# Two weight blocks in one transfer with rows of 16 KB, and a ring of ten places taken two at a time

**Profiler page.** One profiled execution on the slowest core, in us unless ns is written; L12 is line 12 of the kernel. 1 busy time (PEld: TensorE's weight loads), 2 busy tenths in 40 slices (PEclk: granted clock), 3 DMA queues, 4 the chain that ended last, 5 costly groups with the idle time before them and its releaser, 6 DMA issues.

```text
span 448.4 us, 7195 instructions; the slowest of 8 cores (446.7 to 448.4 us)
## 1 busy us (share of the span) xinstructions
PE 368.2 (82%) x2321; PEld 268.4 (60%) x2321; DVE 296.4 (66%) x413; ACT 242.2 (54%) x300; POOL 35.3 (8%) x90
## 2 busy tenths in 40 slices
PE   1474999985965999989999866957967999998992
PEld 0132679753634776768776444643836878877781
DVE  0426678773517678777896544854769788888864
ACT  1104573662305688686873434514426887877852
POOL 8620108300000000000000000000000000000000
PEclk9985999998766999999999959977897999999998
DMA  7999999999999999999999999999999999999961
GB/s 195 318 332 318 350 329 337 329 323 324 338 338 337 334 338 332 344 327 340 329 343 336 344 336 345 336 328 328 330 340 342 337 342 338 343 329 327 341 238 49
DMA packets 20845, 144.18 MB, mean 322 GB/s; under 512 B 2381, under 2 KB 2637, under 8 KB 3785
## 3 DMA queue, kind: packets, MB, share of 16 engines
q1 hardware_dynamic: 20442, 142.82, 95.1%
q0 software_dynamic: 224, 0.66, 0.4%
q10 hardware_dynamic: 144, 0.26, 0.2%
HBM read 142.54 MB, written 1.18 MB: 321 GB/s over the span
## 4 chain that ended last, share of the span: by engine, by line
DMA 49%; PE 31%; DVE 10%; issue 4%; ACT 3%; SPq 1%; DVEq 0%; ACTq 0%
DMA raw<-in_stream 49%; PE psum L606 18%; DVE w_lo L1028 5%; PE psum L529 3%; PE psum L697 3%; ACT w_hi L809 2%; PE psum L621 1%; PE psum L516 1%; DVE h_lo L1122 1%; SPq L381 1%; PE psum L543 1%; PE psum L779 1%; PE psum L504 1%; DVE ft_lo L1122 1%; PE psum L558 0%
## 5 line engine op out<-in xcount | busy, mean ns | idle before, releaser
L1028 DVE TENSOR_TENSOR w_lo<-raw,w_hi 128x1024 fp32r<-128x1024 f32 x172 | 202.8, 1221 | 65.8 <-ACT w_hi L809 62.4
L809 ACT ACTIVATE w_hi<-raw 128x1024 fp32r<-128x1024 f32 x172 | 174.2, 1053 | 102.6 <-DMA raw<-in_stream 83.1
L606 PE MATMUL psum<-w_hi,h_hi 128*128 128x512 f32 x248 | 104.2, 420 | 35.5 <-DVE w_lo L1028 35.3
L606 PE MATMUL psum<-w_lo,h_hi 128*128 128x512 f32 x248 | 101.2, 408 | 0.0
L606 PE MATMUL psum<-w_hi,h_lo 128*128 128x512 f32 x248 | 100.7, 406 | 0.0
L606 PEld LDWEIGHTS psum<-w_hi,h_hi 128*128 128x128 f32 x248 | 49.3, 199 | 56.4 <-issue 46.4
L529 PE MATMUL psum<-raw,cT 128*32 128x256 f32 x720 | 54.7, 448 | 25.0 <-DMA raw<-in_stream 25.0
L606 PEld LDWEIGHTS psum<-w_hi,h_lo 128*128 128x128 f32 x248 | 49.1, 198 | 11.1
L606 PEld LDWEIGHTS psum<-w_lo,h_hi 128*128 128x128 f32 x248 | 49.3, 199 | 9.5
L529 PEld LDWEIGHTS psum<-raw,cT 128*32 128x32 f32 x720 | 23.9, 123 | 51.9 <-issue 43.5
L606 PE MATMUL psum<-w_hi,ft_hi 128*128 128x512 f32 x96 | 38.9, 405 | 5.6 <-DVE w_lo L1028 5.6
(11 more groups left out here) (137 smaller groups left out, 262.1 us busy)
## 6 DMA issues: line engine op xcount, KB each, us to landing
raw<-in_stream SPq DMA_DIRECT2D x133, 1024.0 KB, 29.8
raw<-in_stream SPq DMA_DIRECT2D x2, 512.0 KB, 28.2
x<-in_x SPq DMA_DIRECT2D x1, 512.0 KB, 9.1
ws_t<-in_ws_t SPq DMA_DIRECT2D x1, 512.0 KB, 27.9
w_pool<-in_w_pool SPq DMA_DIRECT2D x1, 256.0 KB, 23.1
out_y<-xn SPq DMA_DIRECT2D x1, 256.0 KB, 2.5
out_y<-xn ACTq DMA_DIRECT2D x1, 256.0 KB, 2.7
slot<-in_slot SPq DMA_DIRECT2D x1, 197.0 KB, 33.8
```

Of the source, the lines that this page charges most:

```text
L606: mm = nc.tensor.matmul(out[:, b, :], act[a][:, k0 + kk, :], w[c][:, piece * BANK:(piece + 1) * BANK], start=(first and kk == 0 and i == 0 ...
L809: sc.activation(w_hi[:, (2 * s + half) % HALVES, :], raw[:, n % RING, half * D:(half + 1) * D], ACT.Copy)\
L1028: dv.tensor_tensor(w_lo[:, buf, :], raw[:, n % RING, half * D:(half + 1) * D], w_hi[:, buf, :].bitcast(F32), ALU.subtract).then_inc(lo_rea ...
```

**Starting point.**

| | before |
|---|---|
| median of 3 runs | 446.49 us |
| the profiled execution, its own time | 449.92 us |
| its span, slowest core | 448.4 us (all cores 446.7 to 448.4) |
| granted TensorE clock, mean of the span | 0.923 on the slowest core (0.914 to 0.927) |
| busy: TensorE, VectorE, ScalarE, GpSimd | 82%, 66%, 54%, 8% |
| DMA packets, bytes, mean rate | 20845, 144.18 MB, 322 GB/s |
| the chain that ended last | DMA 49%, TensorE 31%, VectorE 10%, issue 4%, ScalarE 3% |

**Reference program.**

```python
def trunk(x, c, conv_hist, pool_hist, pos0, ...):
    for l in range(DEPTH):                                   # DEPTH = 2, D_MODEL = 1024, D_FF = 4096
        sh1, sc1, gt1, sh2, sc2, gt2 = adaln(c, w_ada[l], b_ada[l])      # w_ada[l]: 1024 x 6144
        h = rmsnorm(x, g_mix[l]) * (1 + sc1) + sh1
        if l % 2 == 0:
            out, ch, ph = even_mixer(h, ..., w_in_ab[i], ..., w_out_ab[i])
        else:
            out, vrows = odd_mixer(h, w_in_c[j], ..., w_out_c[j])
        x = x + gt1 * out
        h = rmsnorm(x, g_ffn[l]) * (1 + sc2) + sh2
        f = jnp.square(jax.nn.relu(h @ w_ffn1[l])) @ w_ffn2[l]
        x = x + gt2 * f
    return rmsnorm(x, g_final), ...
```

**Change tried.** Blocks 10 to 129 are transferred in pairs: one `dma_start` of 2 MB into two neighbouring places, from an input array in which the two blocks of a pair lie side by side, so that each row is one piece of 16 KB. Blocks 0 to 9 and 130 to 135 are still transferred singly. The ring has 10 places. A pair is issued when the places of both its blocks are free, and both blocks count as landed when the whole pair has.

```diff
-PITCH = BLOCK + 64
+PITCH = 2 * BLOCK + 64
-RING = 11
+RING = 10
+JOINED = range(RING, 13 * RING)
...
         def raw_landed(eng, n):
-            eng.wait_ge(raw_full[n % RING], 16 * (n // RING + 1))
+            if n in JOINED:
+                eng.wait_ge(raw_full[n % RING // 2 * 2], 16 * (n // RING + 1))
+            elif n % 2:
+
+                eng.wait_ge(raw_full[n % RING], 16 if n < RING else 32)
+            else:
+                eng.wait_ge(raw_full[n % RING], 16 * (n // RING + 1))
...
                 for n in range(lo, hi):
+                    if n in JOINED and n % 2:
+                        continue
                     slot_free(n)
-                    sp.dma_start(raw[:, n % RING, :], I["stream"][n, :, 0:BLOCK]).then_inc(raw_full[n % RING], 16)
+                    if n in JOINED:
+                        slot_free(n + 1)
+                        sp.dma_start(raw[:, n % RING:n % RING + 2, :], I["stream"][n // 2, :, 0:2 * BLOCK])\
+                          .then_inc(raw_full[n % RING], 16)
+                    else:
+                        sp.dma_start(raw[:, n % RING, :], I["stream"][n // 2, :, n % 2 * BLOCK:(n % 2 + 1) * BLOCK])\
+                          .then_inc(raw_full[n % RING], 16)
...
-            stream(RING, RING + 3)
+            stream(RING, RING + 4)
...
-            stream(RING + 3, 2 * RING)
+            stream(RING + 4, 2 * RING)
...
-    ins = {"stream": [len(ORDER), P, PITCH], ...
+    ins = {"stream": [len(ORDER) // 2, P, PITCH], ...
```

More of the change, by code:

```diff
@@ L405, in _ @@
                 cols = slice(half * D, (half + 1) * D)
-                sp.dma_start(raw[:, n % RING, cols], I["stream"][n, :, cols]).then_inc(landed, 16)
+                sp.dma_start(raw[:, n % RING, cols], I["stream"][n // 2, :, n % 2 * BLOCK + half * D:n % 2 * BLOCK + (half + 1) * D]).then_inc(landed, 16)
             sp.wait_ge(out_ready[0], 1)
@@ L1381, in build_program @@
     nc = bass.Bass("TRN2", target_bir_lowering=False)
-    ins = {"stream": [len(ORDER), P, PITCH], "early": [P, E_ALL], "x": [P, D], "x_halo": [HALO, D], "slot": [P, C_ALL],
+    ins = {"stream": [len(ORDER) // 2, P, PITCH], "early": [P, E_ALL], "x": [P, D], "x_halo": [HALO, D], "slot": [P, C_ALL],
            "rows": [1, 3, D], "hist": [LOADED, D],
@@ L1467 @@
     f32 = np.float32
-    stream = np.zeros((len(ORDER), P, PITCH), f32)
+    stream = np.zeros((len(ORDER) // 2, P, PITCH), f32)
     for n, name in enumerate(ORDER):
-        stream[n, :, 0:BLOCK] = weight_block(w, name)
+        stream[n // 2, :, n % 2 * BLOCK:(n % 2 + 1) * BLOCK] = weight_block(w, name)
     b_ada = w["b_ada"].reshape(2, NMOD, D)
```

**Estimate beforehand.** The prediction took the path of the weights as the bound: 25 ns saved per packet gave 12 us of stream, of which about half, 6 us, came off 446.5, for about 440 us; range 428 to 451 in 8 of 10 cases.

**After the run.** Run time stayed within half a per cent, up by 0.41%.

| | before | after |
|---|---|---|
| median, runs of one chip | 446.62 us (445.38 to 447.57, 7 runs) | 448.21 us (447.74 to 450.78, 7 runs) |
| ratio | | 1.0041, 95% interval 1.0025 to 1.0057 |
| profiled execution, its own time | 449.92 us | 447.78 us |
| its span | 448.4 us | 446.1 us |
| DMA packets | 20845 | 12205 |

The changed kernel is 0.4% slower. In some executions the cores of one die run some per cent slower; the ratios leave these out, the medians in us don't, which moves none of them by more than 0.4 us. (One count ahead of the prediction has to be put right: the stream has 134 blocks, so the singles at its end are 130 to 133.)

The account below looks back on a forecast made before the run.

Parts of the forecast that it names:

- The stream bounds the kernel: Path of the weights, 60 to 400 us: DMA engines busy 99 to 100% at 329 to 336 GB/s, TensorE close behind.
- A packet has a fixed part of 80 ns, at least 25 of it gained: Weight packets, blocks joined: perhaps 80 ns fixed per packet; an estimated 25 ns saved, 12 us of stream.
- The price of a 4 KB packet, 240 ns: Window 60 to 100 us: about 60 us of engine time left to 240 packets of about 4 KB and small ones.
- A pair's first block is seen 3.1 us later: Landing of joined blocks: first block seen 3.1 us later, set against the queue's 23.6 to 30.9 us of transfers.
- the depth of the queue: Weight queue: holds 23.6 us, later 30.9; one place fewer and issue by pairs take 3 to 6 us; longest wait 14.6.
- TensorE keeps half of a faster stream: TensorE's near-full stretches: about half of the 12 us stream gain kept, so 6 us come off 446.5.
- The strongest way to the other side, a queue that runs dry: Rate stays 336 GB/s; queue dry for 2 us at two or three stage changes, ending at 451 us; slower overall 0.28.

Follow-up runs that it names:

- the second profile of before: The kernel before, unchanged, run and profiled once more beside the follow-up kernels: 444.24 us, ratio 1.0001 (0.9989 to 1.0013).

**Why the prediction was wrong.**

The forecast was 440 us, 1.5% faster, and the kernel took 448.2 us against 446.6. The main cause of the outcome is that a pair is seen as one: its first block becomes usable only when the second has landed, one block time (about 3.1 us) later. Waiting for both blocks of a pair, with everything still transferred singly in 8 KB rows through a ring of ten, took 447.56 us against 444.36 us with the ring of ten alone, and 444.15 us before. The packets of 16 KB give back 0.5 to 0.7% (pairs with 8 KB rows took 1.0095 of the time before, the changed kernel 1.0041 and 1.0023 in two comparisons), and 0.2 to 0.4% remain as a loss.

- **The stream bounds the kernel: right.** The DMA engines were busy 99 to 100% of 60 to 400 us before and after, at 336 and 340 GB/s from 100 us on.
- **A packet has a fixed part of 80 ns, at least 25 of it gained: wrong, and the first step that failed.** The price of a 4 KB packet, 240 ns, had been got by subtracting some 1480 packets of 8 KB at 390 ns each from one window (60 to 100 us), which left it all the error of the others. The trace has each packet's own time. In that window the 240 packets of 4 KB took 192 ns on average, stores at 159 and loads at 221 mixed, and those of 8 KB 395 ns, which is more than twice 192. For the weight queue of core 0 over the whole span the median is 159 ns for 4 KB, 309 ns for 8 KB and 649 ns for 16 KB, and the shortest of 8 and 16 KB are 307 and 608 ns. Twice 307 less 608 leaves 6 ns of fixed part. The means are 201 ns for 4 KB, 389 ns for 8 KB and 768 ns for 16 KB, so a pair of packets saves 10 ns of 778, which is 1.3%, where 25 to 80 ns were forecast; in the second profile of before the mean at 8 KB was 385 ns, so part of even this may be a difference between executions. All the rest of the mean above the shortest (82 and 160 ns) grows with the bytes, so it is not paid by the packet. Eight cores read at once, and waiting for the memory fits it, though no run with fewer cores was made to show it. The Trainium skill, page "HBM Reference", section "Specifications (TRN2)", gives about 358 GB/s for each of two cores that share a memory; the 336 to 342 GB/s measured here from 100 to 400 us lie just under it. The Trainium skill, page "DMA: Bandwidth & Descriptors", section "Why small descriptors are slow (HBM only)", puts the fixed part of a packet on the DMA engine's internal bus at about 3 cycles, against 8 cycles of data in one of 256 B, which is next to nothing at 8 KB; the 6 ns in 307 measured here agree with that.
- **A pair's first block is seen 3.1 us later: seen, but not charged, and the step that cost the sign.** The sum set it against the depth of the queue, where it costs nothing. It belonged to the chain of waits: after each wait for a weight block stands work that starts at the landing, and the chain that ended last stood on the stream at eight places in the first profile of the kernel before. The delay is paid where the last such wait ends. Here two paths of nearly the same length reach the end: one from block 98, the last block needed ahead of the FFN of the last layer, behind which 117 to 118 us of work follow, and one from the last FFN's own blocks. On some cores of the kernel before the last wait was the one, on others the other. Late landing lengthens both. With it alone block 98 was seen at 326.6 instead of 323.1 us, 14.6 instead of 11.1 us lay between the last landing and the end, and the span ended at 444.4 instead of 441.2 us. Pairs only from 98 on took 1.0062 of the time before, pairs only up to 97 took 0.9991 (0.9971 to 1.0012). Splitting pair 98 alone gave nothing back (1.0044): the chain then stood last on a pair of the last FFN, at 397 to 413 us on all eight cores.
- **TensorE keeps half of a faster stream: not shown, and it mattered little.** The gain to be shared was far smaller. The 10 ns of 778 are an estimated 4.8 us of the 372 us that the joined blocks take, and 2.4 to 3.2 us arrived in the time; no run shows whether TensorE kept the rest.
- **The strongest way to the other side, a queue that runs dry: wrong cause, right side by luck.** That the rate would stay as it is whatever the packet was right to within 1 to 2%, but no queue ran dry. One place fewer cost nothing (1.0006, 0.9994 to 1.0018), and in the changed kernel the DMA engines are busy for 99 to 100% of every long window from 60 to 400 us, with 18.6 to 25 us of transfers still queued.

**What to carry to other kernels.**

Joining transfers makes the consumer see the first part later by the time of the second, and in a kernel whose transfer queue is full this, not the queue's depth, is the price. Look up which block the chain of waits stands on last, and on every core, since two chains can be nearly as long: there a delay of one transfer is a delay of the end. Pairs ahead of that place cost no more here than their packets gave back (0.9991 of the time before, so joining only these gained nothing clear of the noise either). Before hoping for larger packets, divide the time of the packets by their bytes, each size taken from its own records and not from what a window leaves over: where two sizes take the same time per byte, little is left to gain, here 0.5 to 0.7%.

**What the runs showed of the hardware.**

- The fixed part of a DMA packet from HBM was about 6 ns, from the shortest of 8 and 16 KB (307 and 608 ns), while the mean packet took 26% longer than the shortest (389 and 307 ns; 768 and 608 ns). The slow ones are not rare: 34% of the 8 KB packets of core 0 took 8 ns or more above the shortest.
- The 16 completions of one transfer do not come together: in the first profile of before the median time from the first to the last was 4.1 to 6.4 us by core, longer than the 3.1 us in which a block moves (3.1 to 5.7 us in the second profile), so the engines work on different blocks at once and a block is usable only with the slowest of them.
- The rate of one and the same kernel differed between two profiles by as much as the change could bring: 336 GB/s in one and 340 GB/s in the other, with last landings at 436.0 and 430.0 us. Whether the chip or the execution made the difference is not shown.
